# Row sums of the modulation in the first projection: sixteen separate products, or four sets of four at four column positions

### What does this kernel compute?

```python
mod = jax.nn.silu(c) @ w_ada + b_ada          # 2048 -> 6 x 2048
shift1, scale1, gate1, shift2, scale2, gate2 = jnp.split(mod, 6, axis=-1)
h = rmsnorm(x, norm1_g) * (1 + scale1) + shift1
proj = h @ w_in                               # all branches of block 1
```

### What was edited?

The row sums are taken four at a time. There are four accumulators in place of three, and once four are full, TensorE issues four products, each with a left side of 32 columns at its own column position of the array, so that row `4r + j` lands in partition `32j + r` of the bank. The bias is loaded into the same layout, later in the phase and into freed columns of another buffer that GpSimd zeroes first, and the result is stored with four DMAs in place of one.

```diff
-        COND_SLOTS, PIECES, ACCS = 4, 2, 3
+        COND_SLOTS, PIECES, ACCS = 4, 2, 4
+        SUM_GROUPS, SUM_M = 4, 32
...
         def sums_after(m):
-            return range(quarters_of(m - 1).start // SLOTS if m else 0, quarters_of(m).start // SLOTS)
+            per = SLOTS * SUM_GROUPS
+            return range(quarters_of(m - 1).start // per if m else 0, quarters_of(m).start // per)
...
-            sp.dma_start(cond_bias[:], by_row(io["b_ada"][0, 2 * D:6 * D])).then_inc(cond_bias_in, 16)
...
+                if m == BIAS_AT:
+                    sp.wait_ge(bias_zero, 1)
+                    for j in range(SUM_GROUPS):
+                        sp.dma_start(cond_bias[group_rows(j)], rows_of_group(io["b_ada"][0, 2 * D:6 * D], j)).then_inc(cond_bias_in, 16)
...
-            sp.dma_start(by_row(e.mod_rows[0]), cond_rows).then_inc(cond_stored, 16)
-            sp.wait_ge(cond_stored, 16)
+            for j in range(SUM_GROUPS):
+                sp.dma_start(rows_of_group(e.mod_rows[0], j), cond_rows[group_rows(j)]).then_inc(cond_stored, 16)
+            sp.wait_ge(cond_stored, 16 * SUM_GROUPS)
...
+                if m == BIAS_AT - 1:
+                    pool.wait_ge(split.free, split.free_after(CONTEXT * SLOTS))
+                    pool.memset(cond_bias, 0.0).then_inc(bias_zero, 1)
...
-                for g in sums_after(m):
-                    pe.wait_ge(cond_summed, g + 1)
-                    pe.matmul(ps[0:ADA2, 0], pick[:, ADA2 - g:2 * ADA2 - g], cond_acc[g % ACCS],
-                              start=(g == 0), stop=(g == ADA2 - 1), skip_group_check=True).then_inc(cond_done, 1)
+                for r in sums_after(m):
+                    pe.wait_ge(cond_summed, (r + 1) * SUM_GROUPS)
+                    for j in range(SUM_GROUPS):
+                        mm = pe.matmul(ps[SUM_M * j:SUM_M * (j + 1), 0], pick[:, ROWS_EACH - r:ROWS_EACH - r + SUM_M], cond_acc[j],
+                                       start=(r == 0), stop=(r == ROWS_EACH - 1), skip_group_check=True, tile_position=(0, SUM_M * j))
+                    mm.then_inc(cond_done, 1)
...
                         if k == KB - 1 and g >= ACCS:
-                            dve.wait_ge(cond_done, g - ACCS + 1)
+                            dve.wait_ge(cond_done, g // SUM_GROUPS)
...
-            dve.tensor_tensor(cond_rows, ps[0:ADA2, 0], cond_bias[:], ALU.add).then_inc(cond_ready, 1)
+            dve.tensor_tensor(cond_rows, ps[:, 0], cond_bias, ALU.add).then_inc(cond_ready, 1)
```

More of the change, by code:

```diff
@@ L369, in phase_projection @@
         N = len(CHUNKS)
+        BIAS_AT = CONTEXT * SLOTS + 4
         TILES = N * SLOTS
@@ L388, in sums_after @@
         def sums_after(m):
-            return range(quarters_of(m - 1).start // SLOTS if m else 0, quarters_of(m).start // SLOTS)
-        cond_acc = (e.lat[:, 0, 11 * CG:12 * CG], e.lat[:, 1, 11 * CG:12 * CG], e.lat[:, 1, 0:CG])
-        pick = sb("cond_pick", [P, 2 * ADA2])
-        cond_bias, cond_rows = sb("cond_bias", [ADA2, CG]), e.lat[0:ADA2, 1, RG:RG + CG]
+            per = SLOTS * SUM_GROUPS
+            return range(quarters_of(m - 1).start // per if m else 0, quarters_of(m).start // per)
+        cond_acc = (e.lat[:, 0, 11 * CG:12 * CG], e.lat[:, 1, 11 * CG:12 * CG], e.lat[:, 1, 0:CG], sb("cond_acc", [P, CG])[:])
+        ROWS_EACH = ADA2 // SUM_GROUPS
+        pick = sb("cond_pick", [P, ROWS_EACH + SUM_M])
+        cond_bias, cond_rows = e.lat[:, 0, RG:RG + CG], e.lat[:, 1, RG:RG + CG]
+        group_rows = lambda j: slice(SUM_M * j, SUM_M * j + ROWS_EACH)
+        bias_zero = sem("cond_bias_zero")
         gate_rows, gates_out, gates_turned = e.lat[0:2 * N_GATES, 0, 0:2 * T], sem("gates_out"), sem("gates_turned")
@@ L401, in phase_projection @@
         gates_kept = sem("gates_kept")
-        by_row = lambda ap: ap.rearrange("(g n) -> g n", n=CG)
+        rows_of_group = lambda ap, j: ap.rearrange("(r j n) -> j r n", n=CG, j=SUM_GROUPS)[j]
         blocks = lambda ap: ap.rearrange("p (b t) -> p b t", b=TB)
@@ L448, in columns @@
                 if c == N - 1:
-                    act.wait_ge(cond_done, ADA2)
+                    act.wait_ge(cond_done, ADA2 // SUM_GROUPS)
                     act.wait_ge(gates_kept, 1)
@@ L479, in _ @@
                     pool.wait_ge(pick_zero, 1)
-                    pool.memset(pick[:, ADA2:ADA2 + 1], 1.0).then_inc(pick_ready, 1)
+                    pool.memset(pick[:, ROWS_EACH:ROWS_EACH + 1], 1.0).then_inc(pick_ready, 1)
                 if m == SLOTS:
@@ L601, in _ @@
             dve.tensor_tensor(e.gates[:], both[:, :, 1], e.gates[:], ALU.add).then_inc(gates_kept, 1)
-            dve.wait_ge(cond_done, ADA2)
-            dve.wait_ge(cond_bias_in, 16)
-            dve.tensor_tensor(cond_rows, ps[0:ADA2, 0], cond_bias[:], ALU.add).then_inc(cond_ready, 1)
+            dve.wait_ge(cond_done, ADA2 // SUM_GROUPS)
+            dve.wait_ge(cond_bias_in, 16 * SUM_GROUPS)
+            dve.tensor_tensor(cond_rows, ps[:, 0], cond_bias, ALU.add).then_inc(cond_ready, 1)
     ring.turn += N
```

### What did one profiled run look like?

One profiled execution on the slowest core, in us unless ns is written; L12 is line 12 of the kernel. 1 busy time (PEld: TensorE's weight loads), 2 busy tenths in 40 slices (PEclk: granted clock), 3 DMA queues, 4 the chain that ended last, 5 costly groups with the idle time before them and its releaser, 6 DMA issues. The chain is left out here.

```text
span 3546.8 us, 31260 instructions
## 1 busy us (share of the span) xinstructions
PE 2965.9 (84%) x11470; PEld 2090.7 (59%) x11470; DVE 1868.6 (53%) x2361; ACT 1139.1 (32%) x1835; POOL 2387.2 (67%) x1132
## 2 busy tenths in 40 slices
PE   6899999999986666665556775559999999999999
PEld 2677778788863333332222222228888888888887
DVE  1676454641457787868888787761128521211121
ACT  2422244544421111111122111124445344444443
POOL 0344575668846666756677667848767688888887
PEclk7899999999998888877777887879999999999999
DMA  9899754346659999999999999976545456666554
GB/s 381 297 349 325 251 164 131 125 142 214 233 228 425 425 427 425 427 425 427 413 427 426 425 427 423 427 314 202 169 146 197 141 167 198 210 206 204 190 190 166
DMA packets 318276, 1018.99 MB, mean 287 GB/s; under 512 B 21912, under 2 KB 26612, under 8 KB 250796
## 3 DMA queue, kind: packets, MB, share of 16 engines
q1 hardware_dynamic: 241152, 475.59, 39.0%
q0 software_dynamic: 73728, 536.90, 35.9%
q10 hardware_dynamic: 3244, 4.51, 0.3%
HBM read 1012.71 MB, written 4.23 MB: 287 GB/s over the span
## 5 line engine op out<-in xcount | busy, mean ns | idle before, releaser
L654 POOL TENSOR_TENSOR block_weights_lo<-weight_ring,block_weights_hi 128x1024 fp32r<-128x1024 f32 x608 | 1482.3, 2446 | 634.3 <-ACT block_weights_hi L647 525.4
L1733 PE MATMUL banks<-up_rows,pick_diagonal 128*128 128x512 f32 x1024 | 685.1, 831 | 481.2 <-DMA up_rows<-peer_up,picked_experts 426.5
L647 ACT ACTIVATE block_weights_hi<-weight_ring 128x1024 fp32r<-128x1024 f32 x608 | 641.1, 1059 | 978.0 <-PE banks L2762 317.9
L1733 PEld LDWEIGHTS banks<-up_rows,pick_diagonal 128*128 128x128 f32 x1024 | 264.5, 271 | 870.2 <-issue 779.9
L1642 POOL DMA_INDIRECT up_rows<-peer_up,picked_experts x256 | 477.3, 1865 | 346.9 <-PE banks L1733 121.2
L2000 DVE CUSTOM_DVE_ANT_0 down_rows<-down_rows,h_tokens 128x2048 f32<-128x2048 f32 x256 | 584.5, 2291 | 218.8 <-DMA down_rows<-peer_down,picked_experts 213.6
L1634 POOL DMA_INDIRECT down_rows<-peer_down,picked_experts x256 | 420.9, 1644 | 115.3 <-issue 78.1
L1960 DVE SCALAR_TENSOR_TENSOR expert_sum<-up_rows,pick_share,expert_sum 128x2048 f32<-128x2048 f32 x125 | 293.9, 2351 | 53.0 <-ACT pick_share L1841 46.4
L1838 ACT ACTIVATE pick_gelu<-pick_dots 128x2 f32<-128x2 f32 x128 | 26.0, 203 | 882.0 <-DVE pick_dots L2000 881.8
L2205 PE MATMUL banks<-block_weights_hi,h_T_hi 128*128 128x512 f32 x704 | 282.6, 401 | 6.5 <-POOL block_weights_lo L654 6.5
L2207 PE MATMUL banks<-block_weights_hi,h_T_lo 128*128 128x512 f32 x704 | 275.4, 391 | 0.0
(11 more groups left out here) (486 smaller groups left out, 4475.3 us busy)
## 6 DMA issues: line engine op xcount, KB each, us to landing
weight_ring<-w_in SPq DMA_DIRECT2D x232, 1024.0 KB, 4.9
cond_ring<-w_ada SPq DMA_DIRECT2D x128, 512.0 KB, 6.5
weight_ring<-w_ada SPq DMA_DIRECT2D x32, 1024.0 KB, 9.0
weight_ring<-w_out SPq DMA_DIRECT2D x32, 1024.0 KB, 4.9
weight_ring<-peer_query SPq DMA_DIRECT2D x16, 1024.0 KB, 16.6
weight_ring<-w_ret_out SPq DMA_DIRECT2D x8, 1024.0 KB, 4.9
weight_ring<-w_mlstm_out SPq DMA_DIRECT2D x8, 1024.0 KB, 4.8
weight_ring<-w_mem_kv SPq DMA_DIRECT2D x8, 1024.0 KB, 16.0
```

What stands on the lines that cost most here:

```text
L647: act.activation(self.hi[:, self.place(slot, h)], ring.tile[:, slot, h * self.HALF:(h + 1) * self.HALF], ACT.Copy).then_inc(self.hi_ready, 1)
L654: pool.tensor_tensor(self.lo[:, at], ring.tile[:, slot, h * self.HALF:(h + 1) * self.HALF], self.hi[:, at], ALU.subtract).then_inc(ring.us ...
L1733: mm = pe.matmul(ps[:, 4 + b], diag[:, G % 2], up[:, p % ROWS, b * CG:(b + 1) * CG], start=(G % PER_TB == 0), stop=(G % PER_TB == PER_TB - ...
```

### What were the times without the change?

| what | us |
|---|---|
| time, median of 3 runs (3547.64 to 3547.8) | 3547.79 |
| the profiled execution: its own time | 3548.63 |
| the profiled execution: its span on the core | 3546.8 |
| TensorE (PE) busy over the span | 2965.9 |
| VectorE (DVE) busy over the span | 1868.6 |
| granted TensorE clock, mean over the span | 0.909 of full |

### Faster or slower?

New time over old: 0.9961, so close to no change.

The kernel with the change took 3534.80 us (median of 7 runs, 3529.97 to 3537.11) against 3547.64 us (median of 7, 3545.36 to 3551.52) before: a ratio of 0.9961 with a 95% interval of 0.9952 to 0.9970, or 12.8 us less. The profiled execution spans 3530.4 us.

The account below looks back on a forecast made before the run. The prediction took TensorE to bound the first projection: 15.4 us of single products removed less 4.6 us for four sets added gives a gain of 10.8 us, so 3537 us, range 3533 to 3544.

Parts of the forecast that it names:

- TensorE sets the pace in the projection: First projection: TensorE limits, so every row-sum pass removed is time back, unless something behind TensorE becomes the limit.
- The four products overlap: Row sums: four products at four column positions run at once, so a set costs one product, 0.96 us, plus perhaps 0.2.
- The sum: 15.4 - 4.6 = 10.8 us: First projection: 16 single products removed, 15.4 us, less four sets added, 4.6 us, gain 10.8 us.
- A single product was taken at 0.96 us: Row sums before: one product's cost in TensorE's stream, from its start at 149.21 us to the next projection matmul.
- the 0.2 us for the further weight loads of a set: Row sums after: perhaps 0.2 us per set of four, on top of one product's 0.96 us.
- VectorE stops for 4 or 5 us: VectorE may overwrite a buffer only after a set of four, so it stops 4 or 5 us at each of three sums.
- The strongest way to slower: VectorE's stops hold up the weight queue; TensorE starves some 6 us at each of three sets, about 3557 us; slower 0.05.
- The bias load and the four stores end before the phase does: The moved bias load and four stores end within the phase, so all of the 10.8 us gain should show.

### Why was the prediction right?

The main cause of the 12.8 us is that the four products run at once at their four column positions: with everything of the change kept but all four at one position, the kernel took 3544.86 us in place of 3534.80 us, 10.1 us more, and the projection from its fifth weight tile on took 283.4 in place of 273.3 us, again 10.1 us. What is left, some 3 us, came with that kernel as well, against 3548.15 us before, but its interval reaches down to nothing. It fits with fewer breaks of the stream, 4 in place of 16: in the timelines four products behind each other cost 3.64 us and four single ones 4 x 1.05 us, which makes 2.2 us for four sets. That part was not run by itself.

- *TensorE sets the pace in the projection.* Right. The projection lost 12.4 us in the trace, the kernel 12.8 us in the median. With the products left out altogether the projection lost another 5.6 us, so nothing else had taken over in it; the kernel's median fell by 2.9 us only, which is within the noise.
- *The four products overlap, since narrow products of the modulation phase do.* Right. A set at four positions took 0.99 us from its start to the next projection matmul, a single product 0.97 us; at two positions the set cost 1.93 us of the stream, at one 3.64 us, against 1.08 us at four. By the Trainium skill, TensorEngine Tiling (Array Packing), section Theoretical Speedup, a small dimension of at most 32 allows up to 4 times the speed. The traces here agree with that bound, with 3.64 / 1.08 = 3.4 times.
- *The sum: 15.4 - 4.6 = 10.8 us.* Right in kind and somewhat small; two terms were mis-sized. A single product was taken at 0.96 us from a row where TensorE was idle ahead of it. In the middle of the stream it cost 1.05 us, because 0.31 us and not 0.23 us lie between the matmul ahead and it. And the 0.2 us for the further weight loads of a set, which came from no row, were 0.02 us (0.99 against 0.97 us). With 1.05 and 1.08 us the sum is 16 x 1.05 - 4 x 1.08 = 12.5 us. That this meets the 12.4 us of the trace so closely is in part luck: those hold 1.45 us against the change, from seven more matmuls at a granted clock of 0.50 at the start of the projection, and 1.05 us for it, from a wait of TensorE for the first sum that is gone. From the fifth tile on, where neither counts, 15 products less and 4 sets more give 11.4 us, and 11.5 us were measured. There, too, two smaller things nearly cancel: the matmuls behind a product or a set take about 0.13 us longer, and TensorE waits for ScalarE's copies at five places in place of three.
- *VectorE stops for 4 or 5 us at the fifth, ninth and thirteenth sum.* Right in place, a little large: 3.4 us at most, 8.8 us in all three. At the first, both ends came earlier than taken from the trace of before: VectorE stood ready at 211.4 us and not at 214.71 us, and the set began at 213.6 us, where the tile was taken to end near 218 us. VectorE's waits for `w_ada` shrank by 16.8 us.
- *The strongest way to slower: these stops hold up the one queue, and TensorE starves.* It did not happen. In the projection TensorE's matmuls waited 1.4 us for ScalarE's copies and 8.3 us at the start, against 0.8 and 8.6 us before, and not once for weights. Its weight loads show one wait of 0.8 us for a weight tile that GpSimd splits, against two of 1.7 us in all before. With all four products at one position VectorE's stops grew to 13.7 us, and TensorE still showed no new wait.
- *The bias load and the four stores end before the phase does.* Right as far as the trace shows. The bias pieces were issued from 404.5 us on, and VectorE, which adds them to the rows, was held up to 418.4 us by the last set and not by them; it finished the rows at 419.1 us. The four stores were issued from 428.1 us on behind the last weights, and TensorE's last projection matmul started at 434.5 us. When the stores landed is not in the trace, but the next phase's first matmul came 1.92 us behind the last of the projection both before and after.

### What carries over to other kernels?

A product with 16 output rows cost TensorE's stream 1.05 us here, and four with 32 rows at four column positions 1.08 us. So where several are independent and TensorE is the limit, hold them back until there is one for each column position and issue them in a row; the cost went with the depth at one position (1.08, 1.93 and 3.64 us for a depth of one, two and four) and not with the number. The price is longer-lived inputs: before batching, see who refills them and how much idle time that engine has (here VectorE waited 81 us for its loads and could take 9 us of stops). To price a short instruction inside a dense stream, take the distance between the neighbours' starts less one regular slot, and add what the slots behind it are longer (about 0.13 us here); do not take its length, nor a case in which the engine stood idle ahead of it.

### What did the runs show of the hardware that was not expected?

The weight loads of the three further positions cost next to nothing: a set of four took 0.99 us from its start to the next projection matmul, a single product 0.97 us. In a set of the change the loads of all eight passes start within 0.05 us (start us, length us; PEld is the weight load):

```profile
213.58 0.12 PEld L557 LDWEIGHTS banks<-lat_cols,cond_pick 128*32 128x32 f32 x3 [0.35 <-issue]
213.60 0.10 PEld L557 LDWEIGHTS banks<-cond_acc,cond_pick 128*32 128x32 f32 x1
213.61 0.12 PEld L557 LDWEIGHTS banks<-lat_cols,cond_pick 128*32 128x32 f32 x3
213.63 0.11 PEld L557 LDWEIGHTS banks<-cond_acc,cond_pick 128*32 128x32 f32 x1
```

The second load of each position thus starts 0.43 us ahead of its pass at 214.04 us, while the first pass runs, and nothing of it shows in the stream. With only two positions used in turn for the four products, products of different positions again ran beside each other (1.93 us for a set that is two deep), although the third and the fourth product went to positions that were still busy.
